# Windowed attention in an encoder block: scores in row halves, attended rows made transposed in column halves, and a new order of steps

**Trace summary.** How to read it: one execution, slowest core, us unless ns; L and a number is a source line. 1 busy time by engine, 2 the same in 40 slices (tenths; PEclk the granted TensorE clock), 3 DMA queues, 4 the chain that set the end, 5 groups by cost and what they waited for, 6 DMA issues and landing times.

```text
span 541.6 us, 6864 instructions; the slowest of 8 cores (533.1 to 541.6 us)
## 1 busy us (share of the span) xinstructions
PE 504.7 (93%) x2673; PEld 421.6 (78%) x2673; DVE 427.2 (79%) x459; ACT 349.0 (64%) x415; POOL 78.6 (15%) x78
## 2 busy tenths in 40 slices
PE   2799999889999899999999899999999989999995
PEld 2788786677778677888887799978889868888784
DVE  2687886899979978988897777367875588988995
ACT  3785684457846448557677657745757588777773
POOL 0111022621453433255000000000000000000000
PEclk9899999989999899999999799999999999999998
DMA  8952925539242855186789951178989899699961
GB/s 201 308 184 107 301 110 116 197 137 326 81 157 78 168 196 180 77 170 219 275 278 334 322 194 74 35 270 258 320 272 286 266 338 347 250 292 335 341 235 39
DMA packets 18672, 117.47 MB, mean 217 GB/s; under 512 B 2192, under 2 KB 2640, under 8 KB 5968
## 3 DMA queue, kind: packets, MB, share of 16 engines
q1 hardware_dynamic: 18640, 117.03, 67.3%
HBM read 116.47 MB, written 0.56 MB: 216 GB/s over the span
## 4 chain that ended last, share of the span: by engine, by line
PE 66%; DVE 13%; DMA 8%; issue 6%; ACT 4%; POOL 1%; SPq 0%; DVEq 0%; POOLq 0%; ACTq 0%
PE ps L371 19%; PE ps L375 18%; PE ps L374 18%; DVE work L2076 5%; DMA late<-w_all_dram 3%; DVE ring L353 2%; DMA late<-mem_dram 2%; PE ps L859 2%; ACT w_hi L347 2%; DMA work<-sums_dram 2%; PE ps L685 1%; DMA ring<-w_all_dram 1%; PE ps L844 1%; ACT work L1235 1%; PE ps L699 1%
## 5 line engine op out<-in xcount | busy, mean ns | idle before, releaser
L353 DVE TENSOR_TENSOR ring<-ring,w_hi 128x2048 fp32r<-128x2048 f32 x69 | 159.0, 2311 | 21.8 <-ACT w_hi L347 21.4
L347 ACT ACTIVATE w_hi<-ring 128x2048 fp32r<-128x2048 f32 x69 | 132.4, 1920 | 46.5 <-PE ps L375 30.9
L371 PE MATMUL ps<-tokens,w_hi 128*128 128x512 f32 (+2 forms) x288 | 105.0, 364 | 7.4 <-DVE ring L353 3.8
L374 PE MATMUL ps<-tokens,w_hi 128*128 128x512 f32 (+2 forms) x288 | 100.9, 350 | 0.0
L375 PE MATMUL ps<-tokens,ring 128*128 128x512 f32 (+2 forms) x272 | 96.6, 355 | 0.0
L1235 ACT ACTIVATE work<-ps 128x512 f32<-128x512 f32 (+3 forms) x88 | 47.3, 553 | 64.0 <-PE ps L375 27.7
L2076 DVE SCALAR_TENSOR_TENSOR work<-work,taps,work 128x512 f32<-128x512 f32 (+1 forms) x96 | 79.3, 829 | 3.7 <-POOL work L1863 1.0
L371 PEld LDWEIGHTS ps<-tokens,w_hi 128*128 128x128 f32 x288 | 56.8, 197 | 17.0 <-issue 8.2
L371 PE MATMUL ps<-w_hi,work 128*128 128x512 f32 x164 | 65.7, 400 | 1.8 <-DVE work L1974 1.8
L375 PE MATMUL ps<-w_hi,work 128*128 128x512 f32 x164 | 64.5, 393 | 0.0
L374 PEld LDWEIGHTS ps<-tokens,w_hi 128*128 128x128 f32 x288 | 56.7, 197 | 7.5 <-issue 1.2
(11 more groups left out here) (210 smaller groups left out, 855.0 us busy)
## 6 DMA issues: line engine op xcount, KB each, us to landing
ring<-w_all_dram SPq DMA_DIRECT2D x69, 1024.0 KB, 8.6
late<-w_all_dram SPq DMA_DIRECT2D x14, 1024.0 KB, 11.5
tokens<-w_all_dram SPq DMA_DIRECT2D x11, 1024.0 KB, 13.8
work<-sums_dram SPq DMA_DIRECT2D x8, 512.0 KB, 8.0
work<-w_all_dram SPq DMA_DIRECT2D x4, 1024.0 KB, 14.7
work<-x_all_dram SPq DMA_DIRECT2D x4, 512.0 KB, 9.2
ring<-w_all_dram SPq DMA_DIRECT2D x2, 512.0 KB, 10.6
late<-g_ssm_dram SPq DMA_DIRECT2D x1, 1024.0 KB, 8.7
```

What stands on the lines that cost most here:

```text
L347: act.activation(m.w_hi[:, u % NR_HI], m.raw[SLOT[u]], ACT.Copy).then_inc(sem["w_hi_ready"], 1)
L353: dve.tensor_tensor(m.w_lo[SLOT[u]], m.raw[SLOT[u]], m.w_hi[:, u % NR_HI].bitcast(F32), ALU.subtract).then_inc(sem["w_lo_dve"], 1)
L371: mm = pe.matmul(out, l_hi, r_hi, start=start, stop=False)
L374: pe.matmul(out, l_hi, r_lo, start=False, stop=False)
```

**Timings so far.**

| | before |
|---|---|
| median of three runs | 544.92 us |
| profiled execution, slowest core | 543.4 us |
| its span (first to last instruction) | 541.6 us |
| TensorE matmuls busy | 504.7 us, 93% |
| TensorE weight loads busy | 421.6 us, 78% |
| VectorE busy | 427.2 us, 79% |
| ScalarE busy | 349.0 us, 64% |
| DMA | 117.47 MB, mean 217 GB/s |
| chain that ended last | TensorE 66%, VectorE 13%, DMA 8%, issue 6%, ScalarE 4% |

**Reference program.**

```python
s = jnp.einsum('bnqgrd,bnkgd->bngrqk', qb, kb).astype(jnp.float32) * (HEAD_DIM ** -0.5)
...
s = jnp.where(valid[:, None, None], s + bias, -jnp.inf)
...
m = jnp.maximum(jnp.max(s, axis=-1, keepdims=True), sink_b)
p = jnp.exp(s - m)
denom = jnp.sum(p, axis=-1, keepdims=True) + jnp.exp(sink_b - m)
probs = (p / denom).astype(v.dtype)
o = jnp.einsum('bngrqk,bnkgd->bnqgrd', probs, vb)
...
y_attn = windowed_gqa(q, k, v, attn_sink) @ w_br_attn
```

**Modification.** Scores: the two heads of a pair now belong to two key heads, which lie in partitions 0 to 63 and 64 to 127, and their passes alternate between the two row halves of the array, into two banks. The order of the heads (`head_at`), of the sink values and of the rows of `w_br_attn` follows. Attended rows: VectorE multiplies the probabilities by the inverse sums before they are turned; the values are the stationary operand and the turned probabilities of four heads (512 columns) the moving one, and the two key heads write the two partition halves of one bank, already transposed. The turning of attended rows and VectorE's read of them are gone. Besides, the lists of steps of all engines and of the loads are in another order throughout.

```diff
-TURNS += [((s, n), 6 + n) for s in ("o", "merged", "cross", "ffn") for n in range(2)]
+TURNS += [(("o", 0), 1), (("o", 1), 5)]
+TURNS += [((s, n), 6 + n) for s in ("merged", "cross", "ffn") for n in range(2)]
...
+def head_at(n):
+
+    it, i = divmod(n, HALF_HEADS)
+    return it * HALF_HEADS + i % 2 * REP + i // 2
...
-    def score(it, i):
-        n, half = it * HALF_HEADS + i, slice(i // REP * HD, (i // REP + 1) * HD)
-        if n >= 2:
-            pe.wait_ge(sem["s_read"], n - 1)
-        at = REP * it + i % REP
-        product(pe, ps[:, 4 + n % 2, 0:KEYS], (m.q_t[half, at], m.q_lo[half, at]), (m.k_att[half, it], m.k_lo[half, it]),
-                True, True).then_inc(sem["s_done"], 1)
+    def score_pair(it, rep):
+
+        n, at = it * HALF_HEADS + 2 * rep, REP * it + rep
+        passes = ((m.q_t, m.k_att), (m.q_t, m.k_lo), (m.q_lo, m.k_att))
+        for step, (q, k) in enumerate(passes):
+            for half in range(2):
+                rows = slice(half * HD, (half + 1) * HD)
+                if step == 0 and n + half >= 2:
+                    pe.wait_ge(sem["s_read"], n + half - 1)
+                mm = pe.matmul(ps[:, 4 + half, 0:KEYS], q[rows, at], k[rows, it], start=step == 0, stop=step == 2)
+                if step == 2:
+                    mm.then_inc(sem["s_done"], 1)
...
-        pe.wait_ge(sem["p_ready"], it * HALF_HEADS + (4 * t + 3) // 3 + 1)
+        pe.wait_ge(sem["p_normed"], it * HALF_HEADS + (4 * t + 3) // 3 + 1)
...
-        for i in range(4 * part, 4 * part + 4):
-            g = (it * HALF_HEADS + i) // REP
-            for kb in range(3):
-                c = (3 * i + kb) % 4
-                mm = pe.matmul(ps[:, 1, i * HD:(i + 1) * HD], m.pt[:, (3 * i + kb) // 4, c * P:(c + 1) * P],
-                               m.v_att[:, kb, g * HD:(g + 1) * HD], start=kb == 0, stop=kb == 2)
...
+    def attend(it):
+
+        i = TURN["o", it]
+        pe.wait_ge(sem["pt_ready"], 6 * it + 6)
+        if it == 0:
+            pe.wait_ge(sem["proj_read"], RES["gate", 3] + 1)
+        else:
+            pe.wait_ge(sem["s_read"], HEADS)
+        heads_of = flat(m.pt).rearrange("p (h k n) -> p h k n", k=3, n=P)
+        for kb in range(3):
+            for half in range(2):
+                g = 2 * it + half
+                mm = pe.matmul(ps[half * HD:(half + 1) * HD, TURN_BANK[i]], m.v_att[:, kb, g * HD:(g + 1) * HD],
+                               heads_of[:, half::2, kb], start=kb == 0, stop=kb == 2)
+        mm.then_inc(sem["turn_done"], 1)
...
-    def turn_attended(n):
-        pe.wait_ge(sem["o_read"], n + 1)
-        pe.wait_ge(sem["pt_ready"], 12)
-        turn(("o", n), m.o_tm[:, n * BANK:(n + 1) * BANK])
...
     memory_keys(3, 1)
     turn_probs(1, 4)
     turn_probs(1, 5)
-    attend(1, 0)
-    attend(1, 1)
-    turn_attended(0)
-    turn_attended(1)
     attention_branch(0)
+    attend(1)
     attention_branch(1)
...
-    def read_attended(it):
-        dve.wait_ge(sem["o_done"], it + 1)
-        dve.tensor_tensor(heads(m.o_tm[:, it * BANK:(it + 1) * BANK]), heads(ps[:, 1]), bc(m.st_att[:, it, RSUM], HD),
-                          ALU.mult).then_inc(sem["o_read"], 1)
+    def norm_probs(it, part):
+
+        for i in range(4 * part, 4 * part + 4):
+            p = m.s_att[:, it, i]
+            dve.tensor_scalar(p, p, m.st_att[:, it, RSUM, i:i + 1], None, ALU.mult).then_inc(sem["p_normed"], 1)
...
     tokens(0)
+    tokens(1)
     load_identity()
-    tokens(1)
     first_half()
+    load_token_gain()
     tokens(2)
-    load_token_gain()
     tokens(3)
     unit("x", 0, 0)
+    unit("x", 0, 1)
+    load_step_weights()
+    unit("q", 0, 0)
+    load_taps()
     load_constants()
```

More of the change, by code:

```diff
@@ L279, in open_core @@
     m.st_att = r.take(2, 6, HALF_HEADS)
-    m.o_tm = r.take(D)
+    r.at += D
     after = r.at
@@ L540, in sync_program @@
     unit("mk", 0)
+    unit("mk", 1)
+    unit("mk", 3)
     unit("mk", 2)
-    unit("mk", 1)
     unit("wa", 0)
+    unit("mv", 0)
+    load_resid()
     unit("wa", 1)
-    unit("mk", 3)
-    load_gain("g_cross", 0)
+    unit("wa", 2)
     unit("wa", 3)
-    unit("wa", 2)
-    unit("mv", 0)
     unit("wo", 1)
     unit("wo", 0)
-    load_resid()
+    unit("wo", 3)
+    unit("mv", 1)
     unit("wo", 2)
-    unit("wo", 3)
-    unit("wq", 0)
-    unit("mv", 1)
+    load_gain("g_cross", 0)
     unit("wq", 1)
     unit("wq", 2)
+    unit("wq", 0)
     unit("wq", 3)
+    unit("mv", 2)
     unit("mv", 3)
+    unit("wc", 1)
     unit("wc", 0)
-    unit("mv", 2)
+    unit("gu", 0, 0)
+    unit("gu", 0, 1)
+    load_gain("g_ffn", 2)
     unit("wc", 2)
[L564 to L567, removed]
+    unit("gu", 3, 1)
     unit("wc", 3)
-    unit("gu", 3, 1)
     unit("down", 1)
@@ L572, in sync_program @@
     unit("gu", 1, 0)
+    unit("down", 0)
     unit("gu", 2, 1)
+    unit("gu", 3, 0)
     unit("gu", 2, 0)
+    unit("gu", 5, 0)
+    unit("gu", 4, 0)
+    unit("gu", 4, 1)
     unit("down", 2)
-    unit("down", 0)
-    unit("gu", 4, 1)
-    unit("gu", 3, 0)
     unit("gu", 5, 1)
-    unit("gu", 4, 0)
-    unit("gu", 6, 1)
-    unit("gu", 5, 0)
+    unit("down", 4)
+    unit("gu", 7, 0)
     unit("gu", 6, 0)
     unit("down", 3)
+    unit("gu", 7, 1)
+    unit("down", 5)
+    unit("gu", 6, 1)
     unit("down", 6)
[L586 to L590, removed]
     unit("gu", 8, 0)
     unit("gu", 8, 1)
+    unit("down", 8)
     unit("gu", 9, 0)
     unit("gu", 9, 1)
+    load_gain("g_final", 4)
+    unit("down", 7)
     unit("gu", 10, 0)
+    unit("down", 10)
     unit("gu", 10, 1)
-    unit("down", 8)
     unit("down", 9)
-    unit("down", 10)
-    load_gain("g_final", 4)
     store_result(0)
@@ L831, in scores @@
             pe.wait_ge(sem["y_read"], GROUPS)
-        for i in range(first, first + 2):
-            score(it, i)
+        score_pair(it, first // 2)
     def turn_probs(it, t):
         n = 6 * it + t
-        pe.wait_ge(sem["p_ready"], it * HALF_HEADS + (4 * t + 3) // 3 + 1)
+        pe.wait_ge(sem["p_normed"], it * HALF_HEADS + (4 * t + 3) // 3 + 1)
         if n >= 2:
@@ L999, in tensor_program @@
     project_early(0, 1)
+    step_sizes()
     project_early(1, 1)
-    step_sizes()
+    turn_step_sizes()
     project(0, 2)
-    conv_turn(0, 0)
-    turn_step_sizes()
     project(0, 3)
     own_columns("q", 0, 0)
+    conv_turn(0, 0)
     own_columns("q", 0, 1)
     own_columns("q", 1, 0)
+    own_columns("q", 1, 1)
+    conv_turn(0, 1)
     turn_query(0)
-    own_columns("q", 1, 1)
     project(0, 4)
-    conv_turn(0, 1)
+    project(0, 5)
     turn_query(1)
-    project(0, 5)
-    running_sums()
     conv_turn(0, 2)
     own_columns("z", 0, 0)
+    running_sums()
     conv_turn(0, 3)
     own_columns("z", 0, 1)
+    conv_turn(0, 4)
     turn_sums()
-    conv_turn(0, 4)
     project(1, 0)
+    project(1, 1)
     states(0, 0)
-    project(1, 1)
+    project(1, 2)
+    correlate(0)
+    project(1, 3)
     states(0, 1)
-    correlate(0)
     offsets(0, 0)
     states(0, 2)
-    project(1, 2)
-    offsets(0, 1)
-    project(1, 3)
     conv_turn(1, 0)
     project(1, 4)
+    conv_turn(1, 1)
+    offsets(0, 1)
     project(1, 5)
     own_columns("z", 1, 0)
-    conv_turn(1, 1)
+    conv_turn(1, 2)
     own_columns("z", 1, 1)
-    conv_turn(1, 2)
+    conv_turn(1, 3)
     diagonal(0)
-    conv_turn(1, 3)
     project(2, 0)
@@ L1044, in tensor_program @@
     project(2, 1)
+    branch(0, 0)
     states(1, 0)
-    branch(0, 0)
-    states(1, 1)
     branch(0, 1)
-    states(1, 2)
+    project(2, 2)
+    project(2, 3)
     correlate(1)
     offsets(1, 0)
-    offsets(1, 1)
-    project(2, 2)
+    project(2, 4)
+    states(1, 1)
     conv_turn(2, 0)
-    project(2, 3)
-    project(2, 4)
-    conv_turn(2, 1)
+    states(1, 2)
     project(2, 5)
     own_columns("z", 2, 0)
+    conv_turn(2, 1)
+    diagonal(1)
     conv_turn(2, 2)
-    diagonal(1)
+    offsets(1, 1)
     conv_turn(2, 3)
     own_columns("z", 2, 1)
+    project(3, 0)
+    conv_turn(2, 4)
     turn_y(1)
-    conv_turn(2, 4)
-    project(3, 0)
     project(3, 1)
@@ L1069, in tensor_program @@
     branch(1, 0)
-    branch(1, 1)
+    correlate(2)
     states(2, 1)
+    offsets(2, 0)
     states(2, 2)
     project(3, 2)
-    correlate(2)
-    offsets(2, 0)
-    offsets(2, 1)
     conv_turn(3, 0)
+    branch(1, 1)
     project(3, 3)
     project(3, 4)
+    project(3, 5)
     conv_turn(3, 1)
-    project(3, 5)
+    diagonal(2)
+    conv_turn(3, 2)
+    offsets(2, 1)
     own_columns("z", 3, 0)
-    conv_turn(3, 2)
-    diagonal(2)
+    own_columns("z", 3, 1)
+    keys(0)
     conv_turn(3, 3)
-    own_columns("z", 3, 1)
     turn_y(2)
+    keys(1)
     conv_turn(3, 4)
-    keys(0)
-    keys(1)
+    branch(2, 0)
     states(3, 0)
-    branch(2, 0)
+    branch(2, 1)
     correlate(3)
+    values(0)
+    offsets(3, 0)
     states(3, 1)
-    branch(2, 1)
-    values(0)
     values(1)
+    states(3, 2)
     own_columns("gate", 0, 0)
-    states(3, 2)
     own_columns("gate", 0, 1)
-    offsets(3, 0)
+    diagonal(3)
```

(385 more changed lines are left out.)

198 lines of the change are left out of this document (89 added, 109 removed).

**Forecast.** TensorE was taken to bound the attention. Its terms save 2.3 us without overlap to 11.8 with all; VectorE takes 2 to 3 back, the order moves 3 either way. Expected 8 us off: 537 us, range 530.5 to 543.5.

**Outcome.** The kernel now needs 3.7% less time.

The changed kernel takes 525.28 us (median of six runs) against 544.59 us before (median of six): faster, ratio 0.9631 with a 95% interval of 0.9608 to 0.9653, which is 20 us.

What follows compares the result with a forecast made beforehand.

Steps and rivals of the forecast that it cites:

- the new order of steps moves at most 3 us: Rest of the program: its work stays, and the new order may move TensorE's 37 us of idle by 3 us either way.
- the 8 us forecast: Whole kernel: 8 us off expected with most overlap present, from a sum of 2.3 (no overlap) to 11.8 us (all).
- TensorE bounds the attention: Attention: TensorE's matmuls busy 20.00 of 20 us from 320 to 340 and 19.24 of the next 20, waits running through them.
- the two halves of the array overlap: Attention: full overlap saves 4.1 us of scores; two attend calls save 0 us one after the other, 5.4 us overlapped.
- the transposes: Attention: the eight transposes of attended rows, 0.11 us each, go; 0.9 us.
- the 1.4 us ahead of the branch product: Between last transpose and branch product: most of 1.4 us goes, as the second attend now follows the first branch step.
- VectorE's payback: Attention: VectorE gains 16 multiplications, at most 8.8 us, and loses two reads of 691 ns; 2 to 3 us taken back.
- The rival with serial halves: Attention and order: halves don't overlap, transposes wait for VectorE's normalisation, order loses 3 us; about 547 us; slower 0.13.

Runs made afterwards that it cites:

- the one edit that aimed at a single gap: The kernel before with ScalarE's read of the third group's z result moved ahead of the second group's high part, last turned tile and squares; ratio 1.0014 (0.999 to 1.0038).

**Why the prediction was wrong.**

I forecast 537 us with a range of 530.5 to 543.5; the kernel takes 525.3. The direction was right, the size fell out of the range.

**The step that failed: that the new order of steps moves at most 3 us.** The prediction allowed 3 us either way for it and put it at nothing in the sum. With the new order alone, up to the end of the Mamba-2 branch and with the old attention, the kernel takes 8.5 us less (ratio 0.9843, 0.9814 to 0.9871; 9.6 us by the mean over the cores). The main cause of the miss of 12 us is this term; the rest is the attention, which gave some 3 us more than the 8 us forecast. The new order acts by taking gaps out of TensorE's work: from 50 us to the end of the Mamba-2 branch they add up to 8.2 us before and 2.0 us after, and the half clock (granted clock 0.5) to 7.7 us before and 0.9 us after. Behind 301 us on core 0 before, passes of 256 columns start 213 ns apart at half clock and 118 ns at full clock, so 6.8 us less of it are about 3.0 us; 6.2 + 3.0 = 9.2, an estimate, beside the 9.8 us by which that branch ends earlier. The waits of TensorE before (core 3, from 60 us to 290 us) name what made the gaps:

```profile
PE ps L729 <- ACT work L1307: 3.9, 1, 3.9
PE ps L371 <- DVE ring L353: 3.8, 3, 2.0
```

These are a turn that waits for a silu behind VectorE's convolution, and low parts of weights that stand behind other steps in VectorE's list. After (core 4, from 60 us to 280 us) the list is:

```profile
PE ps L378 <- DVE ring L360: 2.5, 3, 1.2
PE ps L692 <- POOL work L1902: 1.6, 1, 1.6
```

The rows of before were in the trace; the prediction read the idle time of the whole span as one sum (37 us) and never asked which of its gaps the new lists would close. How much each gap costs by itself was not shown: the one edit that aimed at a single gap, of 2.05 us at 183 us, moved a step that the gap did not wait for, and changed nothing (1.0014, 0.999 to 1.0038).

**That the order needs the loads with it** was not in the prediction at all. With the new order of the compute engines and the old loads the kernel is not clearly faster (0.9987, 0.9963 to 1.0011): TensorE stands 8 us waiting for the gain of the gated norm. With that one load moved up the kernel is 7.7 us faster than before (0.9858, 0.9817 to 0.9898). Where the gaps and the half clock stayed (7.1 and 6.8 us) the gain did not come, and where they went (2.6 and 1.7 us) it came.

**That TensorE bounds the attention was right.** The attention and its branch product went from 69.9 to 58.2 us, 11.7 us less, of which some 1.4 us may be half clock (4.3 us before, 1.2 us after on average, at the rates above).

**That the two halves of the array overlap, on which the prediction put most of its weight, was right, and the overlap is nearly full.** Twelve passes of an attend call take 2.8 us in place of 48 in 5.31, so two calls give 5.1 us; a pair of scores takes 0.73 us in place of 1.24, so eight give 4.1 us; the transposes 0.9 us. That is 10.1 us, and nothing is left of the 1.4 us ahead of the branch product, whose passes now stand directly before and behind the second attend call. TensorE's busy time fell by 14 us in all. With both heads of a pair put back into one half the kernel loses 2.7 us and not 4.1, by two ratios whose intervals just touch (0.968, 0.965 to 0.9709, against 0.9631, 0.9608 to 0.9653); TensorE idles 1.1 us less then, so a part of that gain stands as waiting. The swap of the operands by itself is worth little: twelve passes 0.43 us apart would take 5.2 us, as the 48 narrow ones did (5.31), and with one column half written behind the other, where half of the passes still overlap, a call takes 3.7 us.

**VectorE's payback was over-sized.** I took 2 to 3 us back for sixteen multiplications of at most 0.55 us each. They take 0.42 us (5.6 us in all), TensorE waits for them 1.1 us on the slowest core (the waits of its weight loads from 290 us to 325 us, one row), and its idle time up to the first low split of the attended rows is 3.4 us against 3.1 before.

```profile
PEld ps L855 <- DVE work L2204: 1.1, 2, 0.8
```

The terms above (10.1, 1.4 and 1.4 us of half clock) add up to 12.9 us, 1.2 us more than the 11.7 measured; by this estimate the payback is about 1 us, though VectorE is busy 18.7 of 20 us there.

**The rival with serial halves** (halves that don't overlap, a stall behind VectorE and 3 us lost by the order, 547 us) was wrong in its first condition: passes in different halves start 3 to 7 ns apart. The Trainium skill, "TensorE: Matmul & The Clock Gate", Part 3, section "The mechanism", has tiles start about 4 ns apart, and the trace agrees.

**What stays open.** By their ratios the new order alone gives 8.5 us and the new attention alone 7.2 us, 4 us short of the whole 20. By the mean span over the cores they give 9.6 and 7.6 us, and the second gives 9.5 us once VectorE's read of the first score stands behind the last low split of the gated rows. Together that is 19.1 us of 20. The last 1 us may be noise, or may lie where the old order meets the new attention: from the end of the Mamba-2 branch to the first low split of the attended rows TensorE idles 4.8 us there and 3.4 us in the changed kernel.

**What to carry to other kernels.**

When a change reorders whole lists of steps, read TensorE's gaps one by one, with what ends each, and ask for every gap whether the new list closes it; such gaps cost more than their length where the clock halves behind them (here about 6 us of gaps and 3 us of clock). A new order of compute steps needs its loads checked with it: a single late load of 1 MB took back nearly all of an 8 us gain. Small matmuls are worth putting in different halves of the array. Swapping the operands of the attended product made the transposes needless and put its passes into two column halves that overlap; by the estimate above, the wider moving operand alone would have gained almost nothing. And where a wait is named for a weight load, read also what the matmul behind it waits for: here they were two different engines, and the edit that went by the first changed nothing.

**What the runs showed of the hardware that I had not expected.**

TensorE does not start passes in the written order when they lie in different halves. With three passes of one row half written ahead of three of the other, the fourth in the program started 10 ns after the first, and the pair took 0.73 us, as when they alternate. With six passes of one column half ahead of six of the other, the seventh started at 915 ns, beside the third, and the call took 3.7 us against 2.8. So here it reached three or four passes ahead, and not six. The Trainium skill, "TensorE: Matmul & The Clock Gate", Part 3, section "The mechanism", says that matmuls start and end strictly in program order, with weight loads pulled ahead of them; in these two traces matmuls start out of order, and the measurement decides.

In an attend call of the changed kernel the first pass starts 480 ns ahead of the next in its half and the others 429 ns; both halves read the same buffer, write the same bank and still run side by side.

In the kernels before and after, up to their last few microseconds, the granted clock fell to half for 3.4 or 6.8 us at a time. On core 0 before it fell at 127.1, 185.1 and 301.2 us; TensorE stood idle 2.8 us from 125.8 to 128.6, 2.05 us up to 185.6 and 1.8 us up to 301.2. A gap of 2.4 us at 105.7 us on the same core brought no fall. In the changed kernel a gap of 1.8 us at 289 us brought no fall on core 0, while the same gap on cores 1, 5 and 7, at 285 to 286 us, was followed by 3.4 us of half clock. So a gap of about 2 us is no sure sign of either.
